# First input and weights as one transfer per chunk, and new instruction orders at the end of the stick-breaking stage and in the prefix loop

## The chip, the cores and the metric

The kernel runs on the 8 cores of one Trainium2 chip. The cores exchange nothing: each one owns 256 of the 2048 tokens and recomputes what it needs of the tokens ahead of them. The time of a run is that of the slowest core in device microseconds. Engines are called PE (TensorE), DVE (VectorE), ACT (ScalarE), POOL (GpSimd) and SP (SyncE, which only issues transfers).

## The reference

One decoder layer. A single input projection feeds three groups, and their gated outputs go through one output projection and a LayerNorm.

```python
proj = x @ w_in                         # x: (1, 2048, 1024)
log_a = log_sigmoid(ga @ w_a2 + b_a) / 16
o_gla = _gla(q, k, v, log_a)            # S = exp(G_last)*S + (k*exp(G_last-G))^T v, o = (q*exp(G)) S + intra
o_sb  = _stick_breaking(q, k, v)        # w[t,s] = beta[t,s] * prod_{s<j<t}(1 - beta[t,j])
o_mem = _mem_attn(q, mem, w_mkv)        # softmax attention into 256 memory tokens
mix = concat(o_gla*silu(g_gla), o_sb*silu(g_sb), o_mem*silu(g_mem))
out = layer_norm(ALPHA * x + mix @ w_out)
```

## The kernel before, in words

All large products are made in three passes: every fp32 operand is split into an upper word (`_hi`, a rounded copy made by ACT) and a lower word (`_lo`, the raw value less the upper word, made mostly by DVE), and PE multiplies hi by hi, hi by lo and lo by hi. So every operand costs one ACT instruction, one DVE instruction and a wait between them before PE may read it.

The program has two blocks, each with a hand-written instruction list for each engine; engines meet at counting semaphores.

**`project_own`** projects the core's own 256 tokens. It begins with a stream of five chunks of the contraction (`CHUNKS`: k-blocks 0, 1, 2-3, 4-5, 6-7). Per chunk SP issues one transfer of the input (L208, into `fac_late`) and one of the weights `w_vka` (L210, into `x_raw`); ACT rounds both (L345, L352), DVE makes both lower words (L488, L493) and PE runs 14 matmuls per k-block (L551, L560, L568). After the stream the items `gq`, `mq`, `sq`, `mem`, ... follow from a fixed list (L219), each with a place that must be free (`LANDS`); the first of their products is L592.

**`after_own`** first runs 32 stick-breaking steps (8 key blocks by 4 heads), in which PE also projects keys, values and the GLA inputs of the seven earlier 256-token tiles (L1602). Then comes the end of that stage, and with it the start of the decay computation of the prefix: for each of the seven tiles p = 0..6

- `logits(p)` (PE, L1679), `softplus(p)` (ACT: Abs, Exp, Ln, L1094, L1096, L1098), `log_decay(p)` (DVE, L1353);
- running sums `la_sum` of the tile (POOL, L993 and L996);
- for p >= 2 upper and lower words of `la` and `la_sum`: `round_la`, `round_sum` (ACT, L1109, L1114), `split_la`, `split_sum` (DVE, L1359, L1364);
- `sums(p)` (PE, L1704), `decays(p)` (ACT, L1118), `decay_keys(p)` (DVE, L1370), `round_kd(p)` (ACT, L1125), `split_kd(p)` (DVE, L1377);
- the input tile itself: transfer `x_pre` (SP, L950), `round_xn` (ACT, L1132, two halves), `split_xn` (DVE, L1381, two halves);
- `outer(p, i, ks)` (PE, L1720): the product of the tile's inputs and its decayed keys, 24 matmuls for each half i.

PE's order in the loop is `outer(p, 0)` first four k-blocks, `sums(p+1)`, `logits(p+3)`, `outer(p, 0)` last four, `outer(p, 1)`. Two places hold raw input tiles, so `x_pre` of tile p+2 is issued when both lower words of tile p are made. After the loop come the state product (L1743), the attention of the own tokens, the output projection (L1785) and the LayerNorm.

At the end of the stick stage DVE runs `gate_memory` (L1345, it waits for PE's turned memory output), then `log_decay(0, 0)`; the first `sums` waits for the latter.

## Time and profile before

| | us |
|---|---|
| median of 3 runs | 393.61 (393.2 to 394.71) |
| the profiled execution's own time | 391.95 |
| its span on the slowest core (core 4) | 390.0 |
| spans of the other cores | 384.3 to 387.7 |
| PE busy | 365.9 (94% of the span) |
| DVE busy | 283.8 (73%) |
| ACT busy | 209.2 (54%) |
| POOL busy | 59.5 (15%) |

Times in the rows below are microseconds from the start of the span of the core they name, core 4 if none is named. PE's share of 94% says that only the stretches in which it stands still, or in which its matmuls are long, can give anything back. "[1.11 <-DVE keep L1353]" behind a row means that the engine stood still for 1.11 us before this instruction and that the instruction named ended that wait.

### The profile page before, as it was taken

The page shows a single profiled execution, that of the slowest core. Times are in us where ns is not written, and L with a number is a line of the kernel's source. Part 1 is how long each engine was busy: PE and PEld are TensorE (multiplying, and loading weights), DVE is VectorE, ACT ScalarE, POOL GpSimd, SP SyncE. Part 2 cuts the span into 40 slices and gives each one's busy share as a digit, 9 for nine tenths or more (in the row PEclk, how much of TensorE's full clock was granted, in tenths as well). Part 3 has the DMA queues.
Part 4 walks back from the last instruction along what each step waited for, and adds up shares of the span by engine and source line. Part 5 has one row for each costly group of instructions (what it writes and reads, how often), then busy time and mean ns, then how long its engine had stood idle before and what let it go on. Part 6 is the DMA issues. An engine that isn't in the chain of part 4 may idle for free.

```text
span 390.0 us, 7024 instructions; the slowest of 8 cores (384.3 to 390.0 us)
## 1 busy us (share of the span) xinstructions
PE 365.9 (94%) x2816; PEld 353.5 (91%) x2816; DVE 283.8 (73%) x498; ACT 209.2 (54%) x390; POOL 59.5 (15%) x66
## 2 busy tenths in 40 slices
PE   0899999999999999999999999999989899999992
PEld 0799999989999999999999999999979899986881
DVE  0568899893878768677676859888968988655356
ACT  2466668842555454454454445367668985741201
POOL 8400100004000000000000005345612411000002
PEclk9999899998999999999999999999999999999897
DMA  6978153303020030302103032305393575900002
GB/s 137 298 242 281 58 187 111 109 0 121 3 92 18 2 108 2 109 0 66 45 2 109 1 109 90 127 4 213 128 301 113 218 282 150 320 3 2 0 0 108
DMA packets 7681, 41.61 MB, mean 107 GB/s; under 512 B 1105, under 2 KB 1634, under 8 KB 3298
## 3 DMA queue, kind: packets, MB, share of 16 engines
q1 hardware_dynamic: 6882, 40.03, 31.0%
q10 hardware_dynamic: 768, 1.15, 0.8%
q8 instruction: 22, 0.36, 0.4%
q14 instruction: 9, 0.07, 0.1%
HBM read 40.13 MB, written 1.05 MB: 106 GB/s over the span
## 4 chain that ended last, share of the span: by engine, by line
PE 64%; DVE 4%; ACT 4%; DMA 3%; issue 2%; DVEq 0%; ACTq 0%
PE bank L1602 38%; PE bank L1785 6%; PE bank L1636 4%; PE bank L1625 3%; DMA x_raw<-in_x_pre 3%; PE bank L1720 2%; PE bank L1616 2%; PE bank L1617 2%; PE bank L1743 2%; PE bank L1663 1%; ACT x_hi L1132 1%; PE bank L1763 1%; PE bank L1765 1%; DVE x_lo L1381 1%; ACT beta L1096 1%
## 5 line engine op out<-in xcount | busy, mean ns | idle before, releaser
L1602 PE MATMUL bank<-wvka_hi,x_hi 128*128 128x272 f32 (+1 forms) x224 | 65.9, 294 | 0.0
L1602 PE MATMUL bank<-wvka_hi,x_lo 128*128 128x272 f32 (+1 forms) x224 | 64.6, 288 | 0.0
L1602 PE MATMUL bank<-wvka_lo,x_hi 128*128 128x272 f32 (+1 forms) x224 | 64.4, 287 | 0.0
L1314 DVE TENSOR_TENSOR wT_lo<-bank,wT_hi 128x512 fp32r<-128x512 f32 (+1 forms) x32 | 21.6, 674 | 33.8 <-ACT wT_hi L1049 33.6
L1018 ACT ACTIVATE keep<-bank 128x512 f32<-128x512 f32 x28 | 16.8, 599 | 50.7 <-PE bank L1617 50.7
L1602 PEld LDWEIGHTS bank<-wvka_hi,x_hi 128*128 128x128 f32 x224 | 43.0, 192 | 0.0
L1602 PEld LDWEIGHTS bank<-wvka_hi,x_lo 128*128 128x128 f32 x224 | 43.0, 192 | 0.0
L1602 PEld LDWEIGHTS bank<-wvka_lo,x_hi 128*128 128x128 f32 x224 | 43.0, 192 | 0.0
L1298 DVE TENSOR_TENSOR_SCAN prod<-keep,carry 128x256 f32<-128x256 f32 x56 | 38.9, 737 | 0.0
L1049 ACT ACTIVATE wT_hi<-bank 128x512 fp32r<-128x512 f32 (+1 forms) x32 | 18.7, 585 | 34.6 <-PE bank L1625 34.5
L1602 PE MATMUL bank<-x_hi,wk_hi 128*128 128x256 f32 x128 | 36.8, 287 | 0.0
L1602 PE MATMUL bank<-x_lo,wk_hi 128*128 128x256 f32 x128 | 36.3, 283 | 0.0
L1602 PE MATMUL bank<-x_hi,wk_lo 128*128 128x256 f32 x128 | 36.2, 283 | 0.0
L1720 PE MATMUL bank<-kd_hi,x_hi 128*128 128x256 f32 x112 | 32.2, 287 | 1.9 <-DVE kd_lo L1377 1.9
L1720 PE MATMUL bank<-kd_lo,x_hi 128*128 128x256 f32 x112 | 31.8, 284 | 0.0
L1720 PE MATMUL bank<-kd_hi,x_lo 128*128 128x256 f32 x112 | 31.8, 284 | 0.0
L974 POOL TENSOR_TENSOR x_lo<-x_raw,x_hi 128x2048 fp32r<-128x2048 f32 x1 | 4.6, 4626 | 133.7 <-ACT x_hi L1057 133.7
L1602 PEld LDWEIGHTS bank<-x_hi,wk_hi 128*128 128x128 f32 x128 | 24.5, 192 | 0.0
L1602 PEld LDWEIGHTS bank<-x_lo,wk_hi 128*128 128x128 f32 x128 | 24.5, 192 | 0.0
L1602 PEld LDWEIGHTS bank<-x_hi,wk_lo 128*128 128x128 f32 x128 | 24.5, 191 | 0.0
L1720 PEld LDWEIGHTS bank<-kd_hi,x_hi 128*128 128x128 f32 x112 | 21.6, 193 | 2.8 <-issue 2.6
L1720 PEld LDWEIGHTS bank<-kd_lo,x_hi 128*128 128x128 f32 x112 | 21.6, 193 | 0.0
(308 smaller groups left out, 1130.5 us busy)
## 6 DMA issues: line engine op xcount, KB each, us to landing
x_raw<-in_xT SPq DMA_DIRECT2D x7, 1024.0 KB, 5.5
x_raw<-in_x_pre SPq DMA_DIRECT2D x7, 1024.0 KB, 6.4
x_raw<-in_w_gate SPq DMA_DIRECT2D x4, 1024.0 KB, 4.8
wo_raw<-in_w_out SPq DMA_DIRECT2D x4, 1024.0 KB, 8.6
x_raw<-in_w_gv SPq DMA_DIRECT2D x3, 1024.0 KB, 6.4
x_raw<-in_w_own SPq DMA_DIRECT2D x2, 1024.0 KB, 7.4
x_raw<-in_w_mem SPq DMA_DIRECT2D x2, 1024.0 KB, 6.8
x_raw<-in_w_vka SPq DMA_DIRECT2D x3, 528.0 KB, 9.6
```

The source lines that it names most:

```text
L1018: last = nc.scalar.activation(buf[:, s], z, ACT.Sigmoid, scale=scale)
L1049: nc.scalar.activation(hi, turned, ACT.Copy).then_inc(wt_rounded, 1)
L1298: last = nc.vector.tensor_tensor_scan(prod[:, s, t, 0:seen][:, ::-1], k, k, 1.0 if j == 0 else before[:, t, :], ALU.mult, ALU.bypass)
L1314: nc.vector.tensor_tensor(lo, turned, hi.bitcast(F32), ALU.subtract).then_inc(wt_done, 1)
L1602: last = nc.tensor.matmul(out, a, b, start=start, stop=stop)
L1616: nc.tensor.matmul(out, q_both[:, h, queries], k_both[:, j % 2, h, 0:seen], start=True, stop=False)
L1617: last = nc.tensor.matmul(out, q_both[:, h, queries], k_lo[:, j % 2, h, 0:seen], start=False, stop=True)
L1625: last = nc.tensor.transpose(tb[:, at * P:(at + 1) * P], prod[:, n % PROD, t, 1 + i * P:1 + (i + 1) * P], ident[:])
L1636: last = nc.tensor.matmul(ob[:, h, OWN - len(tiles) * P:OWN], v_both[:, j % 2, i, h, :, :].rearrange("p b d -> p (b d)"), turned_words(n)[ ...
L1720: last = nc.tensor.matmul(mt(k), a, b, start=(p == 0 and i == 1 and k % 2 == 0 and n == 0), stop=(p == NPRE - 1 and i == 1 and k % 2 == 1 ...
L1743: last = nc.tensor.matmul(s_ps[:, a, :], mt_sb[:, k, rows], wv_raw[a][:, k * 2 * DV:(k + 1) * 2 * DV], start=(k == 0), stop=(k == KC - 1))
L1785: last = nc.tensor.matmul(y_ps(s, c), g, w, start=(n == 0 and i == 0), stop=(n == KC - 1 and i == 2))
```

## The change

1. **One transfer per chunk at the start.** The host lays the own input and the weights side by side in a new array `first` (128 partitions, 8 k-blocks, 256 + 528 columns), and SP issues one transfer per chunk in place of two. The chunks land in other places: 0 and 1 in the first half of `x_raw`, 2 in the second, 3 in `fac_late`, 4 in `k_all`. ACT and DVE round and split input and weights of a chunk as before, but both now wait for the one transfer. The items `mq` and `sq` may be loaded when chunk 1 and chunk 2 are split, where they waited for chunk 2 and chunk 4.
2. **End of the stick stage.** DVE: `gate_memory` moves behind `log_decay(0, 0)` and the lower words of the last turned weights; `log_decay(0)` moves ahead of `decay_keys(0, 0)`. ACT: `softplus(0)` moves ahead of `decays(0, 0)`.
3. **Prefix loop.** ACT: `decays` comes ahead of `round_la`, and `softplus(p+3)` goes from the middle to the end of an iteration; ahead of the loop the Abs of `softplus(3)` goes ahead of `round_kd(1)`. DVE: `decay_keys` comes ahead of `split_la`, `log_decay` goes to the end. The upper and lower words of the gated stick and memory outputs are made at p = 3 in place of p = 1.
4. **Lower words of the second half tiles.** `split_xn(p, 1)` leaves DVE for all six tiles and becomes `split_second(p)` on POOL, behind the running sums of tile p+1. SP's next `x_pre` waits for both engines.

The core of the diff:

```diff
-                sp.dma_start(x_chunk(c)[0], ins["xT"][0, :, first:end]).then_inc(chunk_loaded[c] if c else x_loaded, 16)
-                sp.dma_start(wv_chunk(c)[0], src).then_inc(chunk_loaded[c], 16)
+                sp.dma_start(chunk_raw(c), ins["first"][:, slice(*CHUNKS[c]), :]).then_inc(chunk_loaded[c], 16)
...
-                if freed_by == "chunk 1":
-                    sp.wait_ge(chunk_split, 2 * 3)
-                elif freed_by == "chunks":
-                    sp.wait_ge(chunk_split, 2 * NC)
+                if freed_by and freed_by.startswith("chunk"):
+                    sp.wait_ge(chunk_split, 2 * int(freed_by[-1]) + 2)
...
+            def split_second(p):
+                pool.wait_ge(xn_rounded, 2 * p)
+                nc.gpsimd.tensor_tensor(x_by_token[1][:, p % 2, 1], xn_raw(p)[:, 1], x_by_token[0][:, p % 2, 1].bitcast(F32),
+                                        ALU.subtract).then_inc(xn_split[1], 1)
...
                 pool.wait_ge(la_summed, summed(p))
+                if p > 1:
+                    split_second(p - 1)
+            split_second(NPRE - 1)
...
             copy_low(3)
+            softplus(0)
             decays(0, 0)
-            softplus(0)
...
             decays(1)
+            magnitudes(3)
             round_kd(1)
             round_la(2)
             round_sum(2)
-            softplus(3)
+            logarithms(3)
             for p in range(1, NPRE - 1):
                 round_xn(p + 1)
+                decays(p + 1)
                 if p + 2 < NPRE:
                     round_la(p + 2)
-                decays(p + 1)
-                if p + 3 < NPRE:
-                    softplus(p + 3)
                 round_kd(p + 1)
                 if p + 2 < NPRE:
                     round_sum(p + 2)
-                if p == 1:
+                if p + 3 < NPRE:
+                    softplus(p + 3)
+                if p == GATED_AT:
...
-                    gate_memory()
                     log_decay(0, 0)
...
+            gate_memory()
             split_low(3)
+            log_decay(0)
             decay_keys(0, 0)
-            log_decay(0)
...
             split_sum(2)
-            split_xn(1, 1)
             log_decay(3)
             for p in range(1, NPRE - 1):
                 split_xn(p + 1, 0)
+                decay_keys(p + 1)
                 if p + 2 < NPRE:
                     split_la(p + 2)
-                decay_keys(p + 1)
-                if p + 3 < NPRE:
-                    log_decay(p + 3)
                 split_kd(p + 1)
                 if p + 2 < NPRE:
                     split_sum(p + 2)
-                split_xn(p + 1, 1)
-                if p == 1:
+                if p + 3 < NPRE:
+                    log_decay(p + 3)
+                if p == GATED_AT:
```

SP at the very start, before (`in_xT` is the input, `in_w_vka` the weights; the last number is elements per partition):

```order
L208 DMA fac_late<-in_xT 128x256
L210 DMA x_raw<-in_w_vka 128x528
...
L208 DMA fac_late<-in_xT 128x512
L210 DMA x_raw<-in_w_vka 128x1056
...
L219 DMA gate<-in_w_own 128x2048
```

SP at the same place in the changed kernel:

```order
L210 DMA x_raw<-in_first 128x784 x2
L210 DMA x_raw<-in_first 128x1568
L210 DMA fac_late<-in_first 128x1568
L210 DMA k_all<-in_first 128x1568
L217 DMA gate<-in_w_own 128x2048
L217 DMA x_raw<-in_w_own 128x2048 x2
```

Ten transfers of chunks have become five with the same bytes.

DVE at the end of the stick stage, before (`gate<-bank,gate` is `gate_memory`, `keep<-bank,beta` is `log_decay`, `bank<-bank,k_all` is `decay_keys`):

```order
L1345 TENSOR_TENSOR gate<-bank,gate 128x2x256
L1353 SCALAR_TENSOR_TENSOR keep<-bank,beta 128x256
L1314 TENSOR_TENSOR wT_lo<-bank,wT_hi 128x512
L1326 TENSOR_TENSOR low_t<-bank,low_t 16x256
L1370 TENSOR_TENSOR bank<-bank,k_all 128x256
L1353 SCALAR_TENSOR_TENSOR keep<-bank,beta 128x256
```

The same place in the changed kernel:

```order
L1373 SCALAR_TENSOR_TENSOR keep<-bank,beta 128x256
L1334 TENSOR_TENSOR wT_lo<-bank,wT_hi 128x512
L1365 TENSOR_TENSOR gate<-bank,gate 128x2x256
L1346 TENSOR_TENSOR low_t<-bank,low_t 16x256
L1373 SCALAR_TENSOR_TENSOR keep<-bank,beta 128x256
L1390 TENSOR_TENSOR bank<-bank,k_all 128x256
```

`log_decay` of both parts of tile 0 has moved up, and `gate_memory` down by two instructions.

POOL in the prefix loop, before (`la_sum` are the running sums; the pair repeats for every tile):

```order
L982 CAST ones_r<-ones 128x128
L984 COPY la_sum<-keep 128x256
L993 TENSOR_TENSOR la_sum<-la_sum,keep 128x256
L996 TENSOR_TENSOR la_sum<-la_sum,keep 128x256
...
L999 TENSOR_TENSOR x_own<-x_own,ln_c 128x1024
```

The same place in the changed kernel, with what each waits for:

```order
L997 TENSOR_TENSOR la_sum<-la_sum,keep 128x256 [waits la_done,la_summed]
L1000 TENSOR_TENSOR la_sum<-la_sum,keep 128x256 [waits la_summed]
L980 TENSOR_TENSOR x_lo<-x_raw,x_hi 128x1024 [waits xn_rounded,la_summed]
L997 TENSOR_TENSOR la_sum<-la_sum,keep 128x256 [waits cum_ready,la_done]
...
L980 TENSOR_TENSOR x_lo<-x_raw,x_hi 128x1024 [waits xn_rounded]
L1006 TENSOR_TENSOR x_own<-x_own,ln_c 128x1024 [waits scaled]
```

From tile 2 on a half tile's lower words (L980) stand between two pairs of running sums.

## Rows read from the trace of the kernel before

**Rows 1.** Spans and granted TensorE clock of two cores

```profile
core 0: 387.7 us, clock 0.981
core 4: 390.0 us, clock 0.973
```

**Rows 2.** PE's waits: engine, line, waited for: total us, times, longest

```profile
PE bank L560 <- DVE wvka_lo L493: 3.5, 2, 2.5
...
PE bank L1720 <- DVE kd_lo L1377: 1.9, 4, 1.1
PE bank L1704 <- DVE keep L1353: 1.7, 2, 1.1
```

**Rows 3.** Timeline of the opening stream: start, duration, instruction, [idle before]

```profile
8.95 0.64 ACT L352 ACTIVATE wvka_hi<-x_raw 128x528 fp32r<-128x528 f32 x1 [2.37 <-DMA x_raw<-in_w_vka]
...
10.40 0.58 PE L560 MATMUL bank<-wvka_hi,x_hi 128*128 128x256 f32 x1 [2.45 <-DVE wvka_lo L493]
...
15.58 1.26 DVE L493 TENSOR_TENSOR wvka_lo<-x_raw,wvka_hi 128x1056 fp32r<-128x1056 f32 x1 [0.28 <-ACT wvka_hi L352]
...
16.89 0.38 PE L560 MATMUL bank<-wvka_hi,x_hi 128*128 128x256 f32 x1 [1.03 <-DVE wvka_lo L493]
...
27.25 0.42 PE L592 MATMUL bank<-x_hi 128*128 128x256 f32 x1 [0.30 <-DVE x_lo L387]
```

**Rows 4.** SP's transfer queue, 0:8, 8:16 and 16:22 us: packets, MB, share

```profile
q1 hardware_dynamic: 539, 0.79, 52.2%
...
q1 hardware_dynamic: 809, 2.15, 95.9%
...
q1 hardware_dynamic: 329, 2.09, 98.6%
```

**Rows 5.** Timeline, end of the stick stage, DVE and PE

```profile
285.06 0.69 DVE L1345 TENSOR_TENSOR gate<-bank,gate 128x512 f32<-128x512 f32 x1 [0.75 <-PE bank L1732]
285.67 0.42 DVE L1353 SCALAR_TENSOR_TENSOR keep<-bank,beta 128x256 f32<-128x256 f32 x1
...
286.14 0.70 PE L1704 MATMUL bank<-keep,later 128*128 128x256 f32 x2 [1.11 <-DVE keep L1353]
...
289.06 0.70 PE L1704 MATMUL bank<-keep,later 128*128 128x256 f32 x2 [0.56 <-DVE keep L1353]
```

**Rows 6.** Timeline, DVE and POOL where both work at once, and DVE alone

```profile
280.17 2.39 POOL L977 TENSOR_TENSOR x_lo<-x_raw,x_hi 128x1024 fp32r<-128x1024 f32 x1 [3.78 <-ACT x_hi L1078]
280.52 3.13 DVE L1479 TENSOR_TENSOR x_lo<-x_raw,x_hi 128x1024 fp32r<-128x1024 f32 x1
...
295.01 1.22 DVE L1381 TENSOR_TENSOR x_lo<-x_raw,x_hi 128x1024 fp32r<-128x1024 f32 x1
...
303.08 1.70 DVE L1381 TENSOR_TENSOR x_lo<-x_raw,x_hi 128x1024 fp32r<-128x1024 f32 x1 [0.25 <-ACT x_hi L1132]
303.77 1.60 POOL L996 TENSOR_TENSOR la_sum<-la_sum,keep 128x256 f32<-128x256 f32 x1
```

**Rows 7.** Timeline of the prefix loop, DVE, POOL and PE

```profile
297.22 0.69 DVE L1353 SCALAR_TENSOR_TENSOR keep<-bank,beta 128x512 f32<-128x512 f32 x1 [0.99 <-ACT beta L1098]
298.88 0.74 POOL L996 TENSOR_TENSOR la_sum<-la_sum,keep 128x256 f32<-128x256 f32 x1
300.39 0.69 DVE L1364 TENSOR_TENSOR wk_lo<-la_sum,wk_hi 128x512 fp32r<-128x512 f32 x1
301.52 0.28 PE L1704 MATMUL bank<-wk_hi,later_r 128*128 128x256 f32 x1
308.31 0.36 PE L1720 MATMUL bank<-kd_hi,x_hi 128*128 128x256 f32 x1 [1.11 <-DVE kd_lo L1377]
337.52 0.36 PE L1720 MATMUL bank<-kd_hi,x_hi 128*128 128x256 f32 x1 [0.35 <-DVE kd_lo L1377]
```

**Rows 8.** First row of the own products on core 0; ACT's last input tile

```profile
27.83 0.28 PE L592 MATMUL bank<-x_hi 128*128 128x256 f32 x1
...
332.80 2.01 ACT L1132 ACTIVATE x_hi<-x_raw 128x1024 fp32r<-128x1024 f32 x2 [3.77 <-DMA x_raw<-in_x_pre]
```

More of the change, by code:

```diff
@@ L75, in project_own @@
     DVE_TAKES = ["ga", "gk", "sv", "gq", "mq", "sq", "km", "vm", "sk", "gv0"]
-    LANDS = {"gq": (2, None), "mq": (0, "chunk 1"), "sq": (1, "chunks"), "mem": (2, "gq"), "km": (0, "mq"), "vm": (1, "sq"),
+    LANDS = {"gq": (2, None), "mq": (0, "chunk 1"), "sq": (1, "chunk 2"), "mem": (2, "gq"), "km": (0, "mq"), "vm": (1, "sq"),
              "wk": (0, "km"), "gv0": (1, "vm"), "next": (0, "wk")}
@@ L125, in project_own @@
         wide_ps = bank[:, 4:6, :]
-        x_loaded, chunk_loaded = sem("own_x_loaded"), [sem(f"own_chunk{c}_loaded") for c in range(NC)]
+        chunk_loaded = [sem(f"own_chunk{c}_loaded") for c in range(NC)]
         chunk_rounded, chunk_split = sem("chunk_rounded"), sem("chunk_split")
@@ L175, in raw_of, with chunk_raw @@
             return raw_at[LANDS[name][0]][:, 0:2 * D]
+        def chunk_raw(c):
+            first, end = CHUNKS[c]
+            return chunk_at[c][:, 0:(end - first) * XW].rearrange("p (k c) -> p k c", c=XW)
         def x_chunk(c, *xs):
-            ks = slice(*CHUNKS[c])
-            return own_raw[:, ks], *(x[:, X_OWN, ks] for x in xs)
+            return chunk_raw(c)[:, :, 0:OWN], *(x[:, X_OWN, slice(*CHUNKS[c])] for x in xs)
         def wv_chunk(c, *xs):
-            first, end = CHUNKS[c]
-            half, n = first // (KC // 2), KC // 2
-            raw = x_raw[:, half, (first - half * n) * VKA:(end - half * n) * VKA].rearrange("p (k c) -> p k c", c=VKA)
-            return raw, *(x[:, first:end, :] for x in xs)
+            return chunk_raw(c)[:, :, OWN:XW], *(x[:, slice(*CHUNKS[c]), :] for x in xs)
         def of_unit(name):
@@ L849, in after_own @@
             "la_summed", "sum_rounded", "cum_ready", "dec_done", "kd_done", "kd_rounded", "kd_split"))
[L850 removed]
+        xn_rounded, xn_split, m_done, mt_ready = sem("xn_rounded"), [sem(f"xn_split{i}") for i in range(2)], sem("gm_done"), sem("mt_ready")
         mt_taken = [sem("mt_taken_act"), sem("mt_taken_dve")]
@@ L948, in _ @@
             for p in range(3, NPRE):
-                sp.wait_ge(xn_split, 2 * (p - 2))
+                for part in xn_split:
+                    sp.wait_ge(part, p - 2)
                 sp.dma_start(xn_raw(p), ins["x_pre"][p]).then_inc(xn_loaded[p % 2], 16)
@@ L955, in _ @@
             sp.dma_start(wv_raw[0], ins["w_gv"][0]).then_inc(wv_loaded, 16)
-            sp.wait_ge(xn_split, 2 * (NPRE - 2))
+            for part in xn_split:
+                sp.wait_ge(part, NPRE - 2)
             sp.dma_start(wv_raw[1], ins["w_gv"][1]).then_inc(wv_loaded, 16)
@@ L1084, in copy_stick, with magnitudes @@
                     nc.scalar.activation(stick_sum[head_rows(h), h // 2, :], ob[0:DH, h, :], ACT.Copy).then_inc(stick_copied, 1)
-            def softplus(p, part=1):
-                cols, count, s = columns(p, part), through(p, part), p % 2
+            def magnitudes(p, part=1):
+                cols, s = columns(p, part), p % 2
+                if p == 0 and part:
+                    act.wait_ge(la_done, through(0, 0))
                 act.wait_ge(logit_ready, p + 1)
@@ L1094, in softplus, with logarithms @@
                 nc.scalar.activation(view, logit[:, s, cols], ACT.Abs).then_inc(abs_done, 1)
+            def logarithms(p, part=1):
+                cols, count, s = columns(p, part), through(p, part), p % 2
+                view = soft[:, s].rearrange("p i c -> p (i c)")[:, cols]
                 act.wait_ge(abs_done, count)
@@ L1098, in softplus @@
                 nc.scalar.activation(view, view, ACT.Ln, bias=1.0).then_inc(ln_done, 1)
+            def softplus(p, part=1):
+                magnitudes(p, part)
+                logarithms(p, part)
             def wk_free(p):
@@ L1139, in take_state_input @@
                 act.wait_ge(mt_ready, b + 1)
-                act.wait_ge(xn_split, 2 * (NPRE - 1))
+                for part in xn_split:
+                    act.wait_ge(part, NPRE - 1)
                 nc.scalar.activation(mt_sb[:, 2 * b:2 * b + 2, :].rearrange("p k c -> p (k c)"), bank[:, MT_BANKS[b], :], ACT.Copy
@@ L1941, in lay_out @@
         "w_k": chunks(cols(SK, HW)),
-        "w_vka": rows(vka).reshape(P, 2, KC // 2 * VKA).transpose(1, 0, 2),
         "memT": rows(mem.T),
@@ L1951, in lay_out @@
         by_tile = [pair.reshape(2, P, D).transpose(1, 0, 2) for pair in pairs]
-        own = {"xT": np.stack([rows(pair.T) for pair in pairs]), "x_pre": np.stack(by_tile[1:]), "x_own": by_tile[0]}
+        own = {"first": np.concatenate([rows(pairs[0].T), rows(vka)], axis=2), "xT": np.stack([rows(pair.T) for pair in pairs[1:]]), "x_pre": np.stack(by_tile[1:]), "x_own": by_tile[0]}
         maps.append({f"in_{name}": np.ascontiguousarray(v) for name, v in {**shared, **own}.items()})
```

26 lines of the change are left out of this document (12 added, 14 removed).

## The prediction

> **What bounds the kernel now.** I read the cores first. Core 4 is the slowest and core 0 shows the usual span [rows 1]; the change touches all cores alike, so the working is for core 4, and core 0 is looked at where it differs. Next come PE's waits. PE is busy for 94% of the span, and its own order of work is what ends last. What it loses lies at the two ends only: 3.5 us in the opening stream behind the lower words of the weights, 1.7 us behind `log_decay` and 1.9 us in four waits behind `split_kd` [rows 2]. Between its first own product at 27.25 and the end of the stick stage no wait of size is on the list. So I read the timelines of the two ends: which chunk PE waits for, and which engine is late in the prefix loop.
>
> **Part 1, one transfer per chunk.** PE starts on chunk 0 at 10.40, stands for 1.03 us before chunk 2 at 16.89, and reaches its own products at 27.25 [rows 3]. From 16.89 on it does not wait until that last row, so whatever brings chunk 2 forward brings the rest of the program forward.
>
> How much earlier is chunk 2 there? The same bytes come in half as many packets. One packet's time is the queue's share times 16 engines times the stretch, over the packets: 0.124 us at 1.5 KB, 0.152 us at 2.7 KB, 0.288 us at 6.4 KB [rows 4]. A line through the last two is 0.054 us and 0.037 us per KB. Chunks 0 and 1 are now 256 packets of 1.0 and 2.1 KB each: 256 x 0.124 / 16 = 2.0 us. As 128 packets of 3.1 KB they take 128 x 0.17 / 16 = 1.4 us. That saves 0.6 us each. Chunk 2 goes from 256 packets of 3.1 KB on average (2.7 us) to 128 of 6.3 KB at 0.285 us (2.3 us), and saves 0.4 us. Sum: 1.6 us earlier for chunk 2.
>
> What is lost: ACT rounded the input of chunk 0 while the weights were still coming (they were there at 8.95 [rows 3]). Now the input's rounding and split (about 0.3 us each on ACT and DVE, start to start) stand behind the one transfer, which costs about 0.6 us, so the 0.6 us of chunk 0 are eaten and PE starts near 10.4 as before. Chunk 0 is 14 long matmuls (the first takes 0.58 us, against 0.28 us later [rows 3, 8]), about 0.21 us apart, 2.9 us; chunk 1 mostly runs at 0.12 us apart, 1.7 us. That ends near 15.1. Chunk 2's lower words, ready at 16.84 (15.58 + 1.26 [rows 3]), come at about 15.3. So this part gives 1.6 us, and the 0.3 us behind the first item before 27.25 [rows 3] go too if that item comes as early: 1.6 to 1.9, I take 1.8. Bounds: nothing if the packets cost by their bytes only (chunk 2 comes when it came). At most 2.8: no waits after 10.4 means 17 matmuls at 0.21 us and 95 at 0.118 us, an end at 25.2, and chunk 0 0.8 earlier at best. Core 0 begins its own products at 27.83 [rows 8], later than core 4, and has the same to gain.
>
> The Trainium skill (DMA: Bandwidth & Descriptors, section Specifications) speaks against this part: a transfer reaches line rate from pieces of 512 bytes up. By that rule the 1 KB rows of before already run at full rate, joining them gives nothing, and the sum would be 1.8 us smaller; the rows say 0.124 us for 1.5 KB against 0.288 us for 6.4 KB, which is half the time for a quarter of the bytes, and I go by them.
>
> **Part 2, the end of the stick stage.** `gate_memory` ran 285.06 to 285.7 and `log_decay(0, 0)` behind it at 285.67; PE's first `sums` waited 1.11 us for it [rows 5]. In the new order it runs before PE arrives (its input was ready, DVE is free from about 284.3), so the 1.11 us go. The second `sums` waited 0.56 us for the other part of tile 0 [rows 5], whose Abs, Exp, Ln came behind `decays(0, 0)`; they now start at about 284.7, 2.5 us earlier, so 0.56 us go too. `gate_memory` itself is needed only at the third k-block of the first `outer`, 5 us later. Gain: 1.67 us, as far as the prefix loop keeps it.
>
> **Part 3, the split on POOL and the port.** Rows 6 show what POOL and DVE do to each other when both read two operands from SBUF. DVE's half tile takes 1.22 us alone. While POOL's took 2.39 us from 280.17 on, DVE's, begun at 280.52, took 3.13: it ran after POOL's end at 282.56, not beside it. At 303.77 it is the other way: POOL's 0.74 us become 1.60, as it waits for DVE's end near 304.7 [rows 6]. The Trainium skill (SBUF — State Buffer, section Who interferes with whom) states this as an exclusive lock held by whichever instruction starts first; by that rule the trace agrees. So 2.39 us of POOL per tile hold up `split_la`, `split_sum` and `split_xn`, while `log_decay`, `decay_keys` and `split_kd` (one operand in PSUM) pass.
>
> Where it bites first: `log_decay(2)` starts at 297.22, POOL's second sum ends at 298.88 + 0.74 = 299.62, 2.4 us later [rows 7]. In the new kernel all of this comes 1.67 us earlier: log_decay at 295.55, POOL free at 297.95, and there stands `split_second(1)`: to 300.35. DVE's `split_la(2)`, which follows `split_kd(1)` and can start 2.5 us after log_decay, at about 298.1, waits to the end of it, and `split_sum(2)` behind it ends at 300.35 + 0.6 + 0.69 = 301.65. If DVE should win the first race, POOL takes the port before `split_sum` and the end is the same. `sums(2)`, before at 301.52 [rows 7] and now due at 299.85, starts at 301.65: a stall of 1.8 us, which eats part 2. Bounds: 0 to 3.0 (the whole 2.39 and one more op).
>
> What comes back: four waits of 1.9 us in total behind `split_kd` [rows 2], the largest 1.11 before `outer(2)` at 308.31, the last 0.35 at 337.52 [rows 7]. `kd(2)` was late because ACT's `softplus(4)`, three instructions, stood between `decays(2)` and `round_kd(2)`. Now from the end of `sums(2)` at 302.6 the chain is ACT, DVE, ACT, DVE at 0.6 to 0.7 us each, about 305.2; `outer(2)` is due 0.4 + 1.4 + 2.9 us after the sums, at 307.3. All four waits go. Also the raw tile is free as soon as POOL is through, some 3 us earlier than when DVE did it last in an iteration; ACT waited 3.77 us for the last tile [rows 8], without PE waiting, so that is cover and no gain. Per iteration the port is needed for POOL 2 x 0.74 + 2.39 = 3.9 us and DVE 1.22 + 2 x 0.69 = 2.6 us, 6.5 of PE's 7.1 (48 + 8 matmuls at 0.12, and 0.4): it fits, with 0.6 us over. I price later stalls at 0.
>
> Net of parts 2 and 3: 1.67 - 1.8 + 1.9 = 1.8 us.
>
> **Sum.** 1.8 + 1.8 = 3.6 us. Against the profiled execution's own 391.95 that is 388.3. Its time lies 1.7 below the median of the runs, so taken from the median: 393.61 - 3.6 = 390.0 us.
>
> **Rivals.**
> - *The bytes bound the start.* All eight cores read at once, and chunks may be limited by what the memory gives. For it: the packets of rows 4 overlap in time with those of seven other cores. Against: the rate rises with packet size. Part 1 is 0: 391.8. The rule on 512 bytes above is this case.
> - *The port keeps more than it gives.* `split_sum` waits behind POOL in each iteration and the 1.9 us are lost again as waits of `sums` (L1704): parts 2 and 3 give 0: 391.8.
> - *Slower.* The same mechanism, larger: if each handover of the port leaves it idle or DVE's instruction misses its turn twice, 6.5 us become more than PE's 7.1. At 7.8 us per iteration PE loses 0.7 x 5 = 3.5 us with no repair: -1.8 + 3.5 = +1.7, 395.3 to 396. It decides from about 1.0 us per iteration of lost port time on. Rows 6 show the next user starting at the other's end, which speaks against it.
> - *More.* `sums(2)` does not stall, since POOL begins `split_second(1)` late, and the start gives 2.8: 1.67 + 1.9 + 2.6 = 6.2: 387.4.
>
> **How the numbers follow.** Forecast 0.52 (its own range 388.5 to 391.4), bytes 0.16, port 0.14, more 0.12, slower 0.06. A difference of 0.5%, 2 us, is what a measurement of this kernel tells from none: 391.6 and 395.6. The forecast and "more" are faster, the two at 391.8 are half faster and half same, the slower one is 0.05 slower and 0.01 same: faster 0.79, same 0.16, slower 0.05. The range from 387.4 to 392.5 takes in both bounds of part 1 and a stall between 0 and 3.
>
> **What the profile after would show.** Right: PE starts chunk 2 near 15.3 and its own products near 25.4; no wait of the first two `sums`; a wait of PE before `sums(2)` of about 1.8 us behind `split_sum`; DVE's `split_la(2)` with a duration near 2.7 us, beside POOL's half tile; no waits behind `split_kd`. Wrong: if the own products begin at 27 again (part 1), if `split_la` keeps 0.69 us beside POOL (the port), or if L1704's waits grow to over 4 us in total.

## The result and the profile after

The changed kernel takes 388.76 us (median of 14 runs, 385.18 to 406.35). The kernel before, run beside it on the same chip, takes 393.46 us (14 runs, 391.57 to 396.14). The ratio is 0.9875, with a 95% interval of 0.9834 to 0.9916. The medians differ by 4.7 us, 1.2%, and the interval allows 3.3 to 6.5 us. The forecast was a gain of 3.6 us, and its range holds the result.

I read the cores first. The profiled execution took 387.75 us:

```profile
core 0: 383.8 us, clock 0.973
...
core 2: 384.9 us, clock 0.965
core 3: 385.9 us, clock 0.959
core 4: 380.1 us, clock 0.989
```

The other four lie between 379.8 and 382.8. Cores 0 to 3 ran at a mean granted clock of 0.959 to 0.977 in this execution, cores 4 to 7 at 0.983 to 0.989. The slowest core is now core 3, and it is also the one with the lowest clock. Core 4, which was the slowest before [rows 1], has gained 9.9 us. So the place where a core gains and the place where the slowest core ends must be read apart.

The waits of PE on core 4, the core of the prediction (engine, line, waited for, total us, times, longest):

```profile
PE bank L548 <- DVE x_hi L384: 7.7, 1, 7.7
PE bank L1722 <- DVE wk_lo L1384: 1.7, 1, 1.7
...
PE bank L557 <- DVE wvka_lo L490: 0.4, 1, 0.4
```

Against [rows 2]: the 3.5 us behind the lower words of the weights are 0.4, the 1.7 us behind `log_decay` are gone and so are the 1.9 us behind `split_kd` (0.2 to 0.4 us are left on cores 0 to 3). One wait is new, 1.7 us before `sums(2)` (L1722, line 1704 before), and all eight cores show it.

**The opening stream** on core 4, timeline of ACT and PE (start, duration, instruction, idle before):

```profile
6.47 0.42 ACT L343 ACTIVATE x_hi<-x_raw 128x256 fp32r<-128x256 f32 x1 [3.00 <-DMA x_raw<-in_first]
...
7.69 0.55 PE L548 MATMUL bank<-x_hi 128*128 128x256 f32 x1 [7.69 <-DVE x_hi L384]
...
8.41 0.58 PE L557 MATMUL bank<-wvka_hi,x_hi 128*128 128x256 f32 x1
...
13.78 0.39 PE L557 MATMUL bank<-wvka_hi,x_hi 128*128 128x256 f32 x1 [0.43 <-DVE wvka_lo L490]
...
23.79 0.30 PE L589 MATMUL bank<-x_hi 128*128 128x256 f32 x1
```

These rows answer to [rows 3]. The weight products of chunk 0 start at 8.41 in place of 10.40, chunk 2 at 13.78 in place of 16.89, the own products at 23.79 in place of 27.25. Core 4 gains 3.5 us there, more than the 2.8 that the prediction took for its upper bound. Over the eight cores the first own product came at 25.45 to 27.83 before (mean 26.8) and comes at 23.2 to 25.0 now (mean 23.9): 2.9 us.

**The port in the prefix loop** on core 5, POOL and then DVE:

```profile
291.60 2.40 POOL L980 TENSOR_TENSOR x_lo<-x_raw,x_hi 128x1024 fp32r<-128x1024 f32 x1
...
298.38 2.75 POOL L980 TENSOR_TENSOR x_lo<-x_raw,x_hi 128x1024 fp32r<-128x1024 f32 x1
```

```profile
291.69 2.86 DVE L1379 TENSOR_TENSOR wk_lo<-keep,wk_hi 128x512 fp32r<-128x512 f32 x1
294.48 0.68 DVE L1384 TENSOR_TENSOR wk_lo<-la_sum,wk_hi 128x512 fp32r<-128x512 f32 x1
...
298.78 0.68 DVE L1397 TENSOR_TENSOR kd_lo<-bank,kd_hi 128x512 fp32r<-128x512 f32 x1
299.38 2.31 DVE L1384 TENSOR_TENSOR wk_lo<-la_sum,wk_hi 128x512 fp32r<-128x512 f32 x1
```

and PE behind it:

```profile
295.30 0.36 PE L1722 MATMUL bank<-wk_hi,later_r 128*128 128x256 f32 x1 [1.72 <-DVE wk_lo L1384]
```

`split_la(2)` (L1379) starts 0.09 us behind POOL's half tile, and takes 2.86 us where it took 0.68 before. `split_sum(2)` (L1384) and PE's `sums(2)` stand behind it. The forecast was about 2.7 us for `split_la(2)` and 1.8 us for the wait. `split_kd` (L1397), with one operand in PSUM, keeps its 0.68 us inside POOL's next half tile. The hold-up of DVE comes back in every iteration: `split_sum(3)` takes 2.31 us, and on every core one of `split_la` and `split_sum` takes 2.1 to 2.9 us for each of the tiles 2 to 6. But only the first makes PE wait.

**The stage as a whole.** From the turned memory output (L1732 before, L1750 now) to the last `outer` it was 57.4 to 59.8 us, mean 58.4, and is 56.1 to 57.9, mean 56.6: 1.8 us, as forecast. On cores 0 to 3, whose granted clock was 1.00 in this stretch both before and after, the means are 58.0 and 56.2. PE's listed waits in the stretch fall from 3.4 to 1.8 us on the mean of the cores, which is 1.5 us of it.

**The tail.** From the last `outer` to the end of the span it was 45.2 to 45.4 us on seven cores and 46.8 on core 4, then the slowest. Now it is 45.2 to 45.4 on six of eight, and on cores 2 and 3 it is 48.0 and 50.3. Busy time by stretch on core 3, then on core 4 (behind the busy times: granted clock, DMA share, GB/s):

```profile
338.00:345.00 7.00, 7.00 (x35) 5.89 (x35) 1.01 (x2) 0.00 (x0) 0.00 (x0) 1.00 0.00 0
345.00:360.00 15.00, 14.88 (x56) 10.36 (x55) 5.45 (x15) 3.29 (x20) 0.00 (x0) 0.68 0.01 1
```

```profile
345.00:360.00 15.00, 14.88 (x73) 11.07 (x72) 7.38 (x17) 4.20 (x22) 0.00 (x0) 1.00 0.00 1
```

PE is busy for 14.88 us of the middle stretch on both, but does 56 matmuls at a granted clock of 0.68 and 73 at 1.00. Cores 2 and 3 were the slowest in nearly all runs of this kernel on this chip, at a mean clock of 0.953 to 0.976. Since the slowest core is the metric, they hand back up to 5 us of what they gained. The gains of single cores up to the last `outer`, 4.9 us on the mean (341.0 to 336.1), are therefore what the steps of the prediction should be held against. The mean span of the eight cores fell by 4.1 us (386.5 to 382.4).

All ratios leave out the runs in which one half of the chip ran at a lower clock and over 1% longer than the other (the profiled execution above is just such a run); on two of the three chips used below most runs were far worse in this, so that some kernels there have no ratio, and their traces are read on the cores whose mean clock is 0.98 or more.

### The profile page after: what moved, and what is told of

It is laid out like the page before. It is cut to its first block, busy times and chain, and to the rows that moved or that the text cites. A ratio compares the mean times of both kernels' runs of the same rounds, so it can differ in the third digit from the quotient of the medians.

```text
span 385.9 us, 7028 instructions; the slowest of 8 cores (379.8 to 385.9 us)
## 1 busy us (share of the span) xinstructions
PE 368.3 (95%) x2816; PEld 356.0 (92%) x2816; DVE 284.5 (74%) x492; ACT 209.5 (54%) x390; POOL 80.5 (21%) x72
## 4 chain that ended last, share of the span: by engine, by line
PE 66%; DVE 6%; ACT 3%; issue 2%; DVEq 0%; ACTq 0%
PE bank L1620 35%; PE bank L1738 8%; PE bank L1803 7%; PE bank L1654 3%; PE bank L1643 3%; PE bank L1634 2%; PE bank L1635 2%; PE bank L1761 2%; PE bank L1722 1%; PE bank L1783 1%; PE bank L1781 1%; DVE x_lo L1498 1%; DVE prod L1314 1%; DVE keep L1373 1%; DVE bank L1390 1%
```

## The experiments

Twelve kernels ran, two of them the changed kernel again, in three groups of four, each group with runs of the kernel before on its own chip. "Stage" is the stretch from the turned memory output to the last `outer`, "own" the start of PE's first own product, as a mean of eight cores.

### The two halves of the change, each alone

`e1_no_first` takes the opening stream of before into the changed kernel; `e2_first_only` takes the new one into the kernel before. The edit is the first two pieces of the change's diff and `LANDS`, backward and forward.

> The changed kernel with part 1 undone (two transfers per chunk, the old places), the rest as changed. Theory A, the two ends add up: the start is worth 2.8 us of the measured 4.7, so this run lies about 1.9 us under the kernel before (ratio 0.995), PE's first own product is back at 25.5 to 27.8, and the wait before the third running sums is 1.7 us as in the changed kernel. Theory B, the clock gives the start back: PE stands still less at the start, the granted clock of the following stages falls for it, and the start is worth little of the whole time: this run then is within 1 us of the changed kernel (ratio 0.988 to 0.990), with a granted clock nearer to that of the kernel before (0.980).

> The kernel before with part 1 alone (one transfer per chunk). Theory A: 2.5 to 2.9 us under the kernel before (ratio 0.993), PE's own products begin between 23.2 and 25.0 on all cores, and the four waits behind the lower words of the decayed keys (1.1 to 2.5 us per core) are all there. Theory B, the clock gives it back: under 1 us (ratio over 0.9975), with a granted clock that is lower by 0.005 or more on several cores after 25 us.

| | ratio, 95% | own | stage | waits of PE in the stage |
|---|---|---|---|---|
| new orders and POOL alone (e1) | 0.9961 (0.9944 to 0.9978) | 26.9 | 56.1 to 56.2 on cores 0 to 3 (granted clock 1.00 there), 57.3 to 58.8 on the others (0.92 to 0.95) | 1.7 before `sums(2)`, 0.2 behind `split_kd` |
| new stream alone (e2) | 0.9943 (0.9922 to 0.9963) | 24.2 | 57.4 to 59.1 | 1.7 behind `log_decay`, 1.1 to 2.9 behind `split_kd` |

The parts add up: 0.9961 x 0.9943 = 0.9904, inside the interval of the whole. In time that is 1.5 us for the orders with POOL and 2.2 us for the stream, 3.7 together on this chip. The ratios of the rival in both expectations, that the clock gives the start back, lie outside both intervals. The stream moves the own products by 2.6 us (26.85 to 24.25) and leaves the waits of the stage as they were, the orders do the reverse.

### The split on POOL, taken back or made later

`e3_split_on_dve` keeps the stream and the orders and puts all second half tiles back on DVE:

```diff
-                if p > 1:
-                    split_second(p - 1)
-            split_second(NPRE - 1)
...
             split_sum(2)
+            split_xn(1, 1)
             log_decay(3)
...
                     log_decay(p + 3)
+                split_xn(p + 1, 1)
```

`e4_pool_later` leaves them on POOL, but the first may start only when DVE has made the lower words of `la_sum(2)`:

```diff
             def split_second(p):
+                if p == 1:
+                    pool.wait_ge(sum_split, 1)
```

> The changed kernel with the lower words of the second half tiles back on DVE at their old places (after the running sums' lower words, at the end of an iteration); the new orders stay. Theory A, the orders give the gain and the move to POOL costs 1.7 us through the shared port: the 1.7 us wait before the third running sums goes, the wait behind the decayed keys stays at 0.2 or less, and the kernel is 0 to 1.7 us faster than the changed one, 4.7 to 6.4 under the kernel before. Rival, DVE needed the relief: the wait of the sums goes but waits of 1.5 us or more appear before the products of the second halves or behind the decayed keys, and the time is that of the changed kernel or more.

> The changed kernel with one wait more: POOL begins the lower words of the second half of tile 1 only when DVE has the lower words of the third running sums. Theory A, the port: the 1.7 us wait goes, DVE's lower words of la take 0.7 us in place of 2.9, and the span of each core falls by 1.0 to 1.7 us against the changed kernel. Rival: the wait only moves, to the second half product of tile 1 or behind the next decayed keys, and the span stays within 0.5 us.

The ratios are 0.9882 (0.986 to 0.9904) and 0.9897 (0.9882 to 0.9912). That of the changed kernel, 0.9875 (0.9834 to 0.9916), is from another chip but overlaps both. In e4 the wait before `sums(2)` is gone, and its place is taken on all eight cores by 1.0 us before `sums(3)` and 0.6 to 1.4 us behind `split_kd`; the stage is 55.9 on core 0, 56.7 to 57.1 on six cores and 58.1 on core 7. So the wait only moves, as the rival had it. In e3 no `sums` waits, and there is a new wait of 0.4 to 1.9 us behind `split_kd` on every core (on core 0 one of 1.0 us more); the stage is 56.0 to 57.2. In the stage the rival came there too, with 1.2 to 1.9 us on six of the eight cores, and not the gain of up to 1.7 us. DVE in e3 on core 2:

```profile
314.92 1.22 DVE L1398 TENSOR_TENSOR x_lo<-x_raw,x_hi 128x1024 fp32r<-128x1024 f32 x1
316.05 1.77 DVE L1532 TENSOR_TENSOR x_lo<-gate,x_hi 128x1024 fp32r<-128x1024 f32 x1
317.74 1.76 DVE L1398 TENSOR_TENSOR x_lo<-x_raw,x_hi 128x1024 fp32r<-128x1024 f32 x1
319.42 0.69 DVE L1387 TENSOR_TENSOR bank<-bank,k_all 128x512 f32<-128x512 f32 x1
```

`decay_keys` (L1387) stands behind the split of the gated output (L1532) and two half tiles, and PE waits 1.85 us at 321.61. That asked for the next kernel.

### The gated split later

`e5_gated_late` is e3 with one number changed:

```diff
-GATED_AT = 3
+GATED_AT = 5
```

> The changed kernel with all lower words of the half tiles back on DVE (as the earlier run with the orders alone) and the split of the gated outputs at p = 5 in place of p = 3. Theory (the orders and the start give everything, POOL nothing; the one wait that the orders left, up to 1.85 us behind split_kd at about 321, comes from the gated split that stands ahead of decay_keys(5) on DVE): that wait goes or falls below 0.5, the stage from the turned memory output to the last outer falls by 1 to 1.5 us to about 55.5, and the ratio is 0.983 to 0.987. Rival (DVE's queue is full in the loop, the wait moves to another tile or to the sums): stage 56 to 57, ratio as with the orders alone, 0.988.

The ratio is 0.9891 (0.9819 to 0.9964). Of the six cores with an even clock, cores 0, 3 and 4 have a stage of 54.4 to 54.6 and cores 1, 2 and 5 one of 55.9 to 56.1. The wait of 1.85 us near 321 is down to 0.2 to 1.0. But on cores 1, 2 and 5 the waits behind `split_kd` still add up to 1.3 to 1.4 us, which I had not expected. ACT on core 2:

```profile
301.11 2.01 ACT L1147 ACTIVATE x_hi<-x_raw 128x1024 fp32r<-128x1024 f32 x2 [1.01 <-DMA x_raw<-in_x_pre]
...
309.00 2.01 ACT L1147 ACTIVATE x_hi<-x_raw 128x1024 fp32r<-128x1024 f32 x2 [1.69 <-DMA x_raw<-in_x_pre]
...
310.91 0.58 ACT L1133 ACTIVATE bank<-bank 128x512 f32<-128x512 f32 x1
```

`round_xn` waits for the transfer of the input tile, and `decays` (L1133) is queued behind it, so `kd` is late:

```profile
313.77 0.35 PE L1737 MATMUL bank<-kd_hi,x_hi 128*128 128x256 f32 x1 [0.76 <-DVE kd_lo L1394]
```

Two things make these transfers late. From tile 4 on they are issued later than in the changed kernel, because their place comes free only when DVE has split the second half of the tile before the last, at the end of an iteration: counted from the turned memory output, tiles 4, 5 and 6 are issued at 23.9, 31.0 and 38.1 us or later, against about 23.1, 29.6 and 35.8. But the transfer of tile 3 is issued at 16.0 us, against 15.9, and ACT waits 1.0 to 1.2 us for it on cores 1, 2 and 5 and 0.1 us at most on cores 0, 3 and 4. What differs there is how long it takes: 7.0 to 7.2 us from issue to landing on the first three, 5.5 to 6.1 on the other three.

In the changed kernel ACT's wait for these transfers is at most 0.89 us ahead of the last tile (1.72 at the last, on core 2), and PE waits 0.2 to 0.4.

### Only the first tile back on DVE

`e8_first_tile_dve` was meant to have the best of both: tile 1, where POOL holds DVE up, on DVE; tiles 2 to 6, where POOL frees the place early, on POOL.

```diff
             split_sum(2)
+            split_xn(1, 1)
             log_decay(3)
...
-                if p > 1:
+                if p > 2:
                     split_second(p - 1)
```

> The changed kernel with the second half of tile 1 alone back on DVE (behind split_sum(2), as before the change); tiles 2 to 6 stay on POOL. Theory: POOL's split for the first tile is what holds DVE up before sums(2) (1.7 us), and for the later ones it is what lets the input transfer be issued earlier, so that the waits behind split_kd, which stand with everything on DVE (1.2 to 1.4 us on half of the cores, ACT waiting 1.7 to 2.9 us for the transfer), do not come: stage near 54.4 on all cores, 1.7 less than in the changed kernel, ratio 0.982 to 0.985. Rival (the port goes on to the next tile): a wait of 1 to 1.7 before sums(3) or sums(4) or behind split_kd(3), stage 55.8 to 56.4, ratio as in the changed kernel.

The ratio is 0.981 (0.9737 to 0.9883, few runs). The stage is 54.4 on cores 0, 2, 5 and 7 and 55.9 to 56.6 on the other four. The wait before `sums(2)` is gone on all, 0.3 us before `sums(3)` is left, and on cores 1, 3, 4 and 6 there is one wait of 1.0 to 1.6 us behind `split_kd`, again behind ACT's wait for a transfer. ACT on core 4, PE behind it, and the issue of tile 3's transfer (KB, us to landing) on core 4 and on core 0:

```profile
302.17 2.01 ACT L1152 ACTIVATE x_hi<-x_raw 128x1024 fp32r<-128x1024 f32 x2 [2.16 <-DMA x_raw<-in_x_pre]
```

```profile
308.05 0.36 PE L1741 MATMUL bank<-kd_hi,x_hi 128*128 128x256 f32 x1 [1.59 <-DVE kd_lo L1399]
```

```profile
x_raw<-in_x_pre SPq DMA_DIRECT2D x1, 1024.0 KB, 8.1
```

```profile
x_raw<-in_x_pre SPq DMA_DIRECT2D x1, 1024.0 KB, 5.7
```

The transfer of tile 3 goes into the place of tile 1, the one that DVE splits here. But it is not issued late for that: it is issued 16.0 to 16.1 us behind the turned memory output on all eight cores, against 15.9 in the changed kernel. It takes 7.2 to 8.1 us on the four cores that wait and 5.7 to 6.2 on the other four. In the repeat `a6_after_third` there are also four cores with a short one (4.8 to 4.9 us) and four with a long one (6.6 to 7.3), and PE waits for none: behind the 1.7 us before `sums(2)` ACT comes to this tile only at 23.0 us, where in e8 it is ready for it at 22.0. What makes the transfer long on some cores is open.

Half of the cores reach the 54.4 that I expected on all; a core with a long transfer is where it was with POOL. And e8, with POOL on tiles 2 to 6, has the same two kinds of cores at the same times (54.4 and about 56) as e5, with no tile on POOL. So what POOL's early free places buy on the later tiles does not show in the stage. The slowest span, 380.2 us, equals the 380.1 of the changed kernel in the same group. So no kernel here was shown to beat the changed one by its time.

### The stick end alone

`e6_stick_end` is the kernel before with part 2 of the change only.

```diff
-            decays(0, 0)
             softplus(0)
+            decays(0, 0)
...
-                    gate_memory()
                     log_decay(0, 0)
...
+            gate_memory()
             split_low(3)
-            decay_keys(0, 0)
             log_decay(0)
+            decay_keys(0, 0)
```

> The kernel before with the orders at the stick stage's end alone (gate_memory down, log_decay(0) and softplus(0) up). Theory: the waits of the first two sums (1.1 and 0.56 us) go and nothing takes their place; the waits behind split_kd stay at 1.1 to 2.5 in total or grow by up to 0.5; the stage from the turned memory output to the last outer is 56.3 to 57.2 against 57.4 to 58.8; ratio 0.995 to 0.998. Rival (the loop of before eats it: tile 2's kd is late by what the sums come sooner): waits behind split_kd grow by 1.1 to 1.7, stage as before, ratio 0.999 to 1.001.

Both waits of the first `sums` are gone, 1.67 us on every core. The waits behind `split_kd` stay: 1.1 to 3.1 us, mean 1.8, against a mean of 1.7 before. The stage is 55.5 to 57.8, mean 56.4. Against the 57.4 to 59.1 (mean 58.1) of the same loop in e2 that is 1.7 us; e2 ran on another chip and the cores of each spread over 1.7 to 2.3 us, so the waits on each core are the firmer evidence. The ratio, 0.9966 (0.991 to 1.0022), is too wide to say more. The whole change gives a stage of 56.1, so the loop with POOL adds only 0.2 to 0.3 us to this.

### POOL's work doubled

In `e9_split_twice` POOL makes the lower words of tile 1's second half two times.

```diff
+                if p == 1:
+                    nc.gpsimd.tensor_tensor(x_by_token[1][:, p % 2, 1], xn_raw(p)[:, 1], x_by_token[0][:, p % 2, 1].bitcast(F32),
+                                            ALU.subtract).then_inc(twice, 1)
+                    pool.wait_ge(twice, 1)
```

> The changed kernel where POOL makes the lower words of tile 1's second half twice, one after the other. Theory (DVE and POOL exclude each other for whole instructions, and the one that waits comes next): split_la(2) waits for the first copy as now and takes about 2.9 us, then POOL's second copy stands as long as split_la runs and split_sum(2) stands behind it: a wait before sums(2) of 1.7 + 2.0 to 2.4, 3.7 to 4.1 us. Rival (split_la is late for another reason than POOL, or DVE's two instructions run between POOL's): the wait stays at 1.7.

The wait before `sums(2)` is 3.9 us on all cores, as the theory had it. POOL and then DVE on core 1:

```profile
291.65 2.40 POOL L981 TENSOR_TENSOR x_lo<-x_raw,x_hi 128x1024 fp32r<-128x1024 f32 x1
294.13 2.67 POOL L984 TENSOR_TENSOR x_lo<-x_raw,x_hi 128x1024 fp32r<-128x1024 f32 x1
```

```profile
291.75 2.84 DVE L1383 TENSOR_TENSOR wk_lo<-keep,wk_hi 128x512 fp32r<-128x512 f32 x1
294.52 2.83 DVE L1388 TENSOR_TENSOR wk_lo<-la_sum,wk_hi 128x512 fp32r<-128x512 f32 x1
```

They take turns. `split_la` waits out the first POOL instruction, POOL's second becomes 2.67 in place of 2.40 because it lets `split_la` go first, and `split_sum` waits out the second. What I had not expected is the stage: 59.4 to 60.5 us, 3.3 to 4.4 more than in the changed kernel, for 2.2 us more of waiting. PE by stretch on core 1 (busy, granted clock, DMA share, GB/s), then its first matmuls behind the wait:

```profile
294.00:297.00 3.00, 0.00 (x0) 1.00 0.00 0
297.00:300.50 3.50, 3.01 (x14) 0.52 0.31 112
300.50:303.00 2.50, 2.50 (x23) 0.99 1.09 282
```

```profile
297.49 0.55 PE L1726 MATMUL bank<-wk_hi,later_r 128*128 128x256 f32 x1 [3.86 <-DVE wk_lo L1388]
297.84 0.41 PE L1726 MATMUL bank<-wk_lo,later_r 128*128 128x256 f32 x1
298.06 0.41 PE L1726 MATMUL bank<-wk_hi,ones_r 128*128 128x256 f32 x1
```

After 3.86 us of standing still PE comes back at a granted clock of 0.52, the 1.2 GHz level, with matmuls 0.21 us apart (0.12 us ahead of the wait), and is at 0.99 again from 300.5 on. The stage loses 2.2 us by the longer wait and 1.1 to 2.2 us beyond it: 1.1 to 1.6 on cores 1, 4, 5 and 7, and 1.9 to 2.2 on cores 0, 2, 3 and 6, where the clock stays low longer (on core 0 it is 0.50 from 296.5 to 302.3). Behind the 1.72 us wait of the changed kernel the clock does not move (PE on core 5):

```profile
293.00:295.30 2.30, 0.58 (x5) 1.00 0.05 18
295.30:298.00 2.70, 2.70 (x22) 1.00 0.94 355
```

That is not so everywhere. In `e1_no_first` on core 4 the same wait of 1.71 us ended at 296.2, PE worked without a stop until 297.8, and then the clock fell (busy times of the five engines, granted clock, DMA share, GB/s):

```profile
297.80:301.20 3.40, 3.40 (x18) 3.40 (x17) 3.17 (x4) 3.10 (x7) 3.24 (x3) 0.50 1.03 422
```

That core has the longest stage of the run, 58.8 us. The other seven cores of e1 and all cores of the result show no such stretch behind this wait.

### What makes the start faster

`e7_two_transfers` reads the new array with two transfers per chunk again:

```diff
-                sp.dma_start(chunk_raw(c), ins["first"][:, slice(*CHUNKS[c]), :]).then_inc(chunk_loaded[c], 16)
+                sp.dma_start(chunk_raw(c)[:, :, 0:OWN], ins["first"][:, slice(*CHUNKS[c]), 0:OWN]).then_inc(chunk_loaded[c], 16)
+                sp.dma_start(chunk_raw(c)[:, :, OWN:XW], ins["first"][:, slice(*CHUNKS[c]), OWN:XW]).then_inc(chunk_loaded[c], 16)
```

`e10_late_items` keeps one transfer and lets `mq` and `sq` wait as long as before:

```diff
-    LANDS = {"gq": (2, None), "mq": (0, "chunk 1"), "sq": (1, "chunk 2"),
+    LANDS = {"gq": (2, None), "mq": (0, "chunk 2"), "sq": (1, "chunk 4"),
```

> The changed kernel, where SP again issues two transfers per chunk (input and weights, rows of 1 KB and 2.1 KB) out of the new array into the new places; ACT waits for both. Theory (number and size of packets): chunk 2 and PE's first own product come as late as before the change, own products at 25.5 to 28 us, about 2.5 us later than in the changed kernel; ratio 0.994 to 0.997. Rival (the freed places, that is mq and sq loaded after chunk 1 and 2, or where chunks land, give the gain): own products stay at 23.2 to 25, ratio 0.986 to 0.990.

> The changed kernel, where mq waits for the split of chunk 2 and sq for that of chunk 4 before they are loaded, as before the change; one transfer per chunk stays. With two transfers per chunk into the same places the first own product came at 24.8 on the mean of the cores, against 23.8 in the changed kernel and 25.5 to 26.8 before. Theory (one us of the gain is the number and size of the packets, the rest the earlier transfers of mq and sq): own product at 24.3 to 25.0, chunk 2 as early as in the changed kernel (13.1 to 14.5) and the difference behind it. Rival (the places do nothing): 23.8 as in the changed kernel.

Own products: 23.5 in e10, as its rival had it, so the places that come free earlier do nothing. In e7 they come at 24.8, earlier than its theory had it (25.5 to 28) and at the late end of its rival's range (23.2 to 25), against 23.5 to 23.8 in the five kernels of the same two groups with the whole new stream, and 25.5 in e6 with the stream of before. So 1.0 to 1.3 us of the gain hang on one transfer in place of two. The other 0.7 us stay with two transfers from the new array. This part is less sure: each kernel has one profile, and the cores of e6 alone spread from 24.0 to 27.7. Whether it is the layout in memory or where the chunks land was not separated.

The size of the packets is not the reason that I gave. SP's queue between 8 and 16 us (packets, MB, share) in e7, in the repeat of the changed kernel, and in e6 with the stream of before, each on core 0:

```profile
q1 hardware_dynamic: 1339, 2.41, 98.0%
```

```profile
q1 hardware_dynamic: 423, 2.51, 98.9%
```

```profile
q1 hardware_dynamic: 887, 2.89, 101.1%
```

One packet is 0.094 us for 1.8 KB in e7 (0.98 x 16 x 8 us / 1339), 0.299 us for 5.9 KB in the changed kernel, 0.146 us for 3.3 KB in e6. That is 0.052, 0.050 and 0.045 us per KB: in the full queue small packets are hardly dearer. The line through [rows 4] gave 0.12 us for 1.8 KB. The Trainium skill (DMA: Bandwidth & Descriptors, section Specifications) says that pieces from 512 bytes up reach line rate, and for the steady rate this case agrees. In the first 8 us every packet is slower per byte, but again not by its size. The same row for 0 to 8 us, of e6 and then of e7:

```profile
q1 hardware_dynamic: 636, 1.00, 62.5%
```

```profile
q1 hardware_dynamic: 912, 1.22, 65.4%
```

That is 0.080 us per KB in e6, at 1.6 KB a packet, and 0.069 in e7, at 1.3 KB. So there the new array or its places help, and not fewer packets.

When each chunk is there says more. The start of ACT's first rounding of a chunk, which waits for all of it, as a mean of the eight cores (all three on one chip):

| | chunk 1 | chunk 2 | chunk 3 | own |
|---|---|---|---|---|
| stream of before (e6) | 9.9 | 12.2 | 14.5 | 25.5 |
| new array, two transfers (e7) | 8.1 | 11.2 | 14.3 | 24.8 |
| new array, one transfer (a5, the changed kernel) | 8.3 | 10.8 | 13.2 | 23.8 |

Core 2 as an example, chunk 1 in e6 and in e7:

```profile
10.58 0.42 ACT L345 ACTIVATE x_hi<-fac_late 128x256 fp32r<-128x256 f32 x1 [5.27 <-DMA x_raw<-in_w_vka]
```

```profile
8.82 0.42 ACT L344 ACTIVATE x_hi<-x_raw 128x256 fp32r<-128x256 f32 x1 [2.33 <-DMA x_raw<-in_first]
```

and chunk 3 in e7 and in a5:

```profile
14.22 0.63 ACT L344 ACTIVATE x_hi<-fac_late 128x512 fp32r<-128x512 f32 x1 [1.03 <-DMA fac_late<-in_first]
```

```profile
13.18 0.63 ACT L343 ACTIVATE x_hi<-fac_late 128x512 fp32r<-128x512 f32 x1 [0.46 <-DMA fac_late<-in_first]
```

So chunk 1 comes 1.6 to 1.8 us earlier by the new array or the new places, and the one transfer adds nothing to that. The one transfer acts later, 0.4 us at chunk 2 and 1.1 us at chunk 3, and this is what is left at the own products.

SP's issues differ too. Before, on core 4, two of them took long:

```profile
3.46 2.10 SPq L210 DMA_DIRECT2D x_raw<-in_w_vka  x1
5.60 2.69 SPq L208 DMA_DIRECT2D fac_late<-in_xT  x1
```

On the mean of the cores the tenth issue ends at 9.4 us before, at 8.3 in e6 and at 7.3 in e7, the fifth and last of the changed kernel at 3.4. For chunk 1 this is not the reason: its second issue ends at 2.60 on core 4 before and on core 0 of both e6 and e7. For chunk 3 in e7 it may be: its second issue ends at 5.12 on core 0, where the one transfer of the changed kernel is issued by 2.60. That the late issues cost the 1.1 us there is likely, and not shown.

### The changed kernel again

`a5_after_again` and `a6_after_third` repeat it for comparison within the second and third group.

> The changed kernel once more, on the chip and against the runs of the kernel before that the next three share, so that they can be compared with it. Both theories: ratio 0.986 to 0.990; PE's first own product at 23.2 to 25 us; a stall of 1.7 us before sums(2) on every core; the slowest core one of those whose granted clock is low at the end.

> The changed kernel a third time, for comparison with the next runs on the same chip. Both theories: ratio 0.986 to 0.991, stage from the turned memory output to the last outer 56.0 to 56.4 on cores with an undisturbed clock, PE's first own product at 23.8 on the mean of the cores, a wait of 1.7 us before sums(2).

The wait before `sums(2)` is 1.7 us on all sixteen cores, the stage 56.1 to 56.2 on all with an even clock, own 23.8 and 23.7. No ratio came from either. In a6 all eight cores end within 378.6 to 380.1 us, so the long tail of cores 2 and 3 does not come with the changed kernel everywhere; it was seen on the chip of the result alone. Whether the change brings it on there is open.

## Why the prediction was right, and where its size was off

- **Part 1, the start: direction right, size and reason wrong.** The failed step is "the 0.6 us of chunk 0 are eaten and PE starts near 10.4 as before", with the packet price under it. I took 1.8 us (bounds 0 to 2.8). On core 4 chunk 0's weight products start 2.0 us earlier and chunk 2 3.1 earlier, where I had 0 and 1.6, and the own products 3.5 us earlier, outside the bounds. The mean gain of the own products is 2.9 us on the result's chip, 2.6 in e2 against e1, and 1.7 to 1.9 in the second group (e6 against a5 and e5). I had taken the first 8 us of [rows 4] for small packets and the rest for large ones, and put a difference between two times of the start down to the size. What the runs show in its place is 1.0 to 1.3 us for one transfer in place of two, at the later chunks, and the rest with the new array or its places, a term that my sum did not have.
- **The rival "the bytes bound the start"** falls by the own products: its rule on the rate holds, and its 391.8 does not follow from it.
- **Part 2, the stick end: right.** 1.67 us were forecast; both waits are gone in e6 and nothing takes their place at the first two `sums`.
- **Part 3, the port: right.** `split_la(2)` takes 2.86 us (forecast 2.7), `sums(2)` is 1.72 us late (1.8), the waits behind `split_kd` go from 1.1 to 2.5 us per core down to 0.4 at most (1.9 to 0), and no later `sums` waits. The Trainium skill (SBUF — State Buffer, section Who interferes with whom) describes an exclusive lock that is held for a whole instruction, and the trace agrees; the doubled split shows that here the two engines took turns.
- **Net of parts 2 and 3: right,** 1.8 us forecast and measured. One term in it is incomplete. I called the earlier free place of the raw tile "cover and no gain", and for the later tiles that holds: e8 and e5 have the same stage. What I did not see is that the 1.7 us before `sums(2)` cover a long transfer of tile 3. Without them, half of the cores wait 1.0 to 1.6 us elsewhere (e8). So against e5, with the splits on DVE, their move to POOL costs half of the cores 1.7 us and the others nothing, and on the slowest core it is worth nothing measurable.
- **The sum.** I forecast 3.6 us. The steps give 2.9 + 1.8 = 4.7 us, and the start of the last `outer` moves by 4.9 on the mean of the cores. That the time also fell by 4.7 is partly luck, since it compares two different cores: core 4, the slowest before, had a tail of 46.8 us, and core 3, the slowest now, gained 6.7 us up to its last `outer` (342.34 to 335.65) and lost 5.0 of it behind.
- **The rivals on the other side** did not come. The loop had 0.6 us over per iteration by my count, and no core shows a wait of `sums` after tile 2. "More" had nearly the right start and a wrong `sums(2)`. Two of its figures do not match: it names 2.8 us for the start and adds up 2.6; with 2.8 it gives 387.2. And the upper end of my range, 392.5, is not the worst of both parts at once, which would be 393.0.

## What to carry to other kernels

Before moving work to GpSimd, list which of the next VectorE instructions read two operands from SBUF. Each that meets it waits for its end, and the price is the wait of whoever stands behind the first such meeting; what it may buy is an earlier free buffer, to be read from when the transfer that reuses it is issued, how long it takes and when it is needed. A stall that goes away can lay bare a long transfer that it had covered. In an opening stream count transfers and issues as well as bytes, look when each chunk is there and not only at the last one, and take a price per packet only from stretches that differ in nothing but the packet's size. Where the slowest core differs from run to run in its clock, add up the steps on each core up to a common instruction, and only then look at the time.

## What was not expected of the hardware

- A stop of PE of 3.86 us was followed, on all eight cores, by a stretch at a granted clock near 0.5 (the 1.2 GHz level), and the stage lost 1.1 to 2.2 us beyond the wait itself. Behind a stop of 1.7 us the clock stayed up on all cores of the result, and fell to 0.50 on one core of e1, after PE had been busy again for 1.6 us.
- On core 3 of the result's chip the clock was 0.68 from 345 to 360 us, right after seven microseconds in which PE was busy throughout at 1.00. Core 4, with the same work, stayed at 1.00. No run explains it.
- One transfer of 1 MB, issued at the same point of the program, took 4.8 to 4.9 us on four cores and 6.6 to 7.3 us on the other four (`a6_after_third`).
- Packets of 1.8, 3.3 and 5.9 KB took 0.052, 0.045 and 0.050 us per KB in a full queue with all eight cores reading.
